# Linear attention's levels in five visits instead of nine, through a second pair of buffers and the head transposes' banks

### What does this kernel compute?

```python
def second_block(x, norm1_g, w_in, ...):
    h = rms_norm_2(x, norm1_g[l])
    proj = jnp.einsum('bsd,de->bse', h, w_in[l])
    p_attn, p_q, p_k, p_v, p_r, p_a, p_gate = jnp.split(proj, _IN_OFFSETS, axis=-1)
    qkv = p_attn.reshape(b, s, 3, N_ATTN_HEADS, ATTN_HEAD_DIM)
    o_attn = dilated_attention(qkv[:, :, 0], qkv[:, :, 1], qkv[:, :, 2], attn_q_norm_g[l], attn_k_norm_g[l])
    gate_logits = (p_a @ gla_gate_up[l] + gla_gate_bias[l]).astype(jnp.float32)
    log_a = jax.nn.log_sigmoid(gate_logits) / GLA_TAU
    o_gla = gated_linear_attention(p_q, p_k, p_v, log_a)     # reshaped to 4 heads, 128 wide keys, 256 wide values
    ...

def gated_linear_attention(q, k, v, log_a):                  # S_t = diag(a_t) S_{t-1} + k_t^T v_t, o_t = q_t S_t
    ...
        bcum = jnp.cumsum(at, axis=2)
        diff = bcum[:, :, :, None, :] - bcum[:, :, None, :, :]
        decay = jnp.exp(jnp.where(causal, diff, -jnp.inf))
        attn = jnp.einsum('bhtk,bhsk,bhtsk->bhts', qt, kt, decay)
        o_intra = jnp.einsum('bhts,bhsv->bhtv', attn, vt)
    ...
```

### Which lines change?

Visit 1 computes levels 0 and 8, visit 3 levels 1 and 2, visit 5 levels 3 and 4, visit 7 levels 5 and 6, visit 8 level 7. The first level of a visit goes into bank 4 (and 5), the second into banks 6 and 7, which the head transposes use. Levels alternate between two pairs of scaled buffers; VectorE still writes one level's pair in each of the visits 1 to 8. A visit's takes stand where the single take stood. The transposes of heads now wait (`gla_taken`) for the takes of all levels of earlier visits, and the second level of a visit waits (`att_T`) for the copies of the heads out of banks 6 and 7. The second key buffer lies where the dilated attention's masks (`dil`) lie, so these are loaded after all nine levels, and with them the weight slabs from `M_R + 2` on, which stand behind them in the queue. The wait for `x_added` ahead of slab `M_IN2 + 5` goes. `r_row` moves.

```diff
--- before.py
+++ after.py
@@ -58,6 +58,10 @@
 
 FAR = 1e30
 LEVELS = 7
+
+
+LEVEL_VISITS = {1: ((0, 4), (LEVELS + 1, 6)), 3: ((1, 4), (2, 6)), 5: ((3, 4), (4, 6)), 7: ((5, 4), (6, 6)), 8: ((7, 4),)}
+TAKEN_BEFORE = {t: sum(len(v) for at, v in LEVEL_VISITS.items() if at < t) for t in range(12)}
 
 
 VEC = {}
@@ -309,7 +313,7 @@
 
         gain0 = area(17600, KT)
         xT = area(17600 + KT, KT, TOKENS)
-        r_row = area(2048, TOKENS)
+        r_row = area(12160, TOKENS)
         warm = area(4096, TOKENS)
         angle = area(25280, 2, TT, 48)
         turns = area(25472, 2, TT, 48)
@@ -330,6 +334,7 @@
         gqk = area(0, 2, TT, 512)
         qe = area(0, GH, TOKENS)
         ke = area(1024, GH, TOKENS)
+        level_qk = ((qe, ke), (area(2048, GH, TOKENS), area(24864, GH, TOKENS)))
         soft = area(2048, GH * TOKENS)
         gv = area(3072, TT, GH * GV)
         gqT = area(5120, GH, TOKENS)
@@ -455,9 +460,11 @@
             sp.dma_start(levels, consts[:, C_LEVEL:C_END].rearrange("p (l c) -> p l c", c=P)).then_inc(s.levels_in, 16)
             for m in range(M_IN2 + 1, M_IN2 + 5):
                 load(m)
-            sp.wait_ge(s.x_added, 1)
+            for m in range(M_IN2 + 5, M_R + 2):
+                load(m)
+            sp.wait_ge(s.gla_level, LEVELS + 2)
             sp.dma_start(dil, consts[:, C_DIL:C_LEVEL].rearrange("p (a c) -> p a c", a=TT)).then_inc(s.dil_in, 16)
-            for m in range(M_IN2 + 5, M_FF2):
+            for m in range(M_R + 2, M_FF2):
                 load(m)
 
 
@@ -1033,32 +1040,32 @@
                     pe.wait_ge(s.gla_kT, 1)
                 else:
                     pe.wait_ge(s.att_T, nth)
+                pe.wait_ge(s.gla_taken, TAKEN_BEFORE[t + 2])
                 turn_tiles(4, lambda a, k: a_tok[:, t % 3, a, k * P:(k + 1) * P], s.att_turned, (6, 7))
 
 
 
-            def level(t):
-                q_, k_ = (gqT, gkT) if t == 8 else (qe, ke)
-                pe.wait_ge(s.gla_qe, min(t + 1, 8))
-                if t == 0:
-                    pe.wait_ge(s.row_taken, 1)
-                else:
-                    pe.wait_ge(s.gla_taken, t)
+            def level(t, first):
+
+
+                q_, k_ = (gqT, gkT) if t == LEVELS + 1 else level_qk[t % 2]
+                if t <= LEVELS:
+                    pe.wait_ge(s.gla_qe, t + 1)
                 for hd in range(GH):
                     if t == 0:
-                        ins = nc.tensor.matmul(bank[:, 4, hd * P:(hd + 1) * P], k_[:, hd, 0:P], q_[:, hd, P:2 * P],
+                        ins = nc.tensor.matmul(bank[:, first, hd * P:(hd + 1) * P], k_[:, hd, 0:P], q_[:, hd, P:2 * P],
                                                start=True, stop=True)
                     else:
                         for a in range(TT):
                             at, half = (hd % 2 * 2 + a) * P, P // 2
                             if t == 1:
-                                ins = nc.tensor.matmul(bank[0:half, 4 + hd // 2, at + half:at + P],
+                                ins = nc.tensor.matmul(bank[0:half, first + hd // 2, at + half:at + P],
                                                        k_[:, hd, a * P:a * P + half], q_[:, hd, a * P + half:(a + 1) * P],
                                                        start=True, stop=True)
                                 continue
                             for e in range(2):
                                 c = a * P + e * half
-                                ins = nc.tensor.matmul(bank[e * half:(e + 1) * half, 4 + hd // 2,
+                                ins = nc.tensor.matmul(bank[e * half:(e + 1) * half, first + hd // 2,
                                                             at + e * half:at + (e + 1) * half],
                                                        k_[:, hd, c:c + half], q_[:, hd, c:c + half],
                                                        start=True, stop=True)
@@ -1071,8 +1078,14 @@
                 if 2 <= t < 3 * AG + 2 and (t - 2) % 3 < 2:
                     turn_heads(t - 2)
                 chunk_rows(n2 + 18 + 4 * t, C_ATT + t, 512, tokens, halves=(2, 3))
-                if 1 <= t <= 9:
-                    level(t - 1)
+                for nth, (lv, first) in enumerate(LEVEL_VISITS.get(t, ())):
+                    if nth == 0:
+                        pe.wait_ge(s.row_taken, 1)
+                        if t > 1:
+                            pe.wait_ge(s.gla_taken, TAKEN_BEFORE[t])
+                    if first == 6 and t > 1:
+                        pe.wait_ge(s.att_T, 2 * ((t - 2) // 3) + min((t - 2) % 3 + 1, 2))
+                    level(lv, first)
 
             pe.wait_ge(s.gla_taken, 9)
             pe.wait_ge(s.att_T, 2 * AG)
@@ -2282,8 +2295,9 @@
                 n = n2 + 18 + 4 * t
                 if 1 <= t <= LEVELS + 1:
                     dve.wait_ge(s.gla_e, t)
-                    nc.vector.tensor_tensor(flat(qe), flat(gqT), z, ALU.mult)
-                    nc.vector.tensor_tensor(flat(ke), flat(gkT), z, ALU.mult).then_inc(s.gla_qe, 1)
+                    q_, k_ = level_qk[(t - 1) % 2]
+                    nc.vector.tensor_tensor(flat(q_), flat(gqT), z, ALU.mult)
+                    nc.vector.tensor_tensor(flat(k_), flat(gkT), z, ALU.mult).then_inc(s.gla_qe, 1)
                 lo(n + 4, n + 5)
                 if 1 <= t <= 3 * AG and (t - 1) % 3 < 2:
                     over_rms(t - 1)
@@ -2305,15 +2319,17 @@
                     v = st[:, 48:64]
                     root_guess(v, v, heads_newton[:, 0], heads_newton[:, 1]).then_inc(s.root_guessed, 1)
 
-                if 1 <= t <= 9:
-                    dve.wait_ge(s.gla_level, t)
-                if t == 1:
-                    nc.vector.tensor_copy(flat(g_cross), bank[:, 4, :]).then_inc(s.gla_taken, 1)
-                elif 2 <= t <= 9:
-                    lv = LEVELS if t == 9 else LEVELS - t + 1
-                    mask = levels[:, lv:lv + 1, :].bitcast(I32).to_broadcast([P, 8, P])
+                for nth, (lv, first) in enumerate(LEVEL_VISITS.get(t, ())):
+                    dve.wait_ge(s.gla_level, TAKEN_BEFORE[t] + nth + 1)
+                    if nth > 0:
+                        dve.wait_ge(s.gla_taken, TAKEN_BEFORE[t] + nth)
+                    if lv == 0:
+                        nc.vector.tensor_copy(flat(g_cross), bank[:, first, :]).then_inc(s.gla_taken, 1)
+                        continue
+                    at = LEVELS if lv > LEVELS else LEVELS - lv
+                    mask = levels[:, at:at + 1, :].bitcast(I32).to_broadcast([P, 8, P])
                     nc.vector.copy_predicated(g_in.rearrange("p h a t -> p (h a) t"), mask,
-                                              bank[:, 4:6, :].rearrange("p b (n t) -> p (b n) t", t=P)).then_inc(
+                                              bank[:, first:first + 2, :].rearrange("p b (n t) -> p (b n) t", t=P)).then_inc(
                                                   s.gla_taken, 1)
 
             def att_norm(u):
```

### What does the profiler show before the change?

How to read it: one execution, slowest core, us unless ns; L and a number is a source line. 1 busy time by engine, 2 the same in 40 slices (tenths; PEclk the granted TensorE clock), 3 DMA queues, 4 the chain that set the end, 5 groups by cost and what they waited for, 6 DMA issues and landing times.

```text
span 806.5 us, 12641 instructions
## 1 busy us (share of the span) xinstructions
PE 801.7 (99%) x4892; PEld 692.2 (86%) x4892; DVE 589.0 (73%) x908; ACT 473.9 (59%) x700; POOL 42.6 (5%) x88
## 2 busy tenths in 40 slices
PE   9999999999999999999999999999999999999998
PEld 8877889888888888888888888999998888888886
DVE  6885799987788888577988863686577755566654
ACT  6876456656656666877565655655844744444442
POOL 0000000000000000003342510100000000000000
DMA  9943345565555653744454553334464556655551
GB/s 328 357 164 106 105 138 177 172 217 186 190 186 195 207 214 129 265 157 157 162 194 155 171 189 125 105 106 130 134 207 157 177 190 208 202 176 194 169 196 52
DMA packets 90351, 142.08 MB, mean 176 GB/s; under 512 B 3840, under 2 KB 56768, under 8 KB 90176
## 3 DMA queue, kind: packets, MB, share of 16 engines
q1 hardware_dynamic: 89728, 140.38, 52.1%
q10 hardware_dynamic: 576, 1.05, 0.4%
HBM read 140.37 MB, written 1.05 MB: 175 GB/s over the span
## 4 chain that ended last, share of the span: by engine, by line
PE 96%; DVE 2%; DMA 1%; SPq 1%; issue 0%
PE bank L511 22%; PE bank L512 21%; PE bank L513 21%; PE bank L600 14%; PE bank L605 8%; PE bank L382 4%; PE bank L1125 1%; PE bank L1148 1%; DMA vec<-in_vectors 1%; PE bank L1061 1%; PE bank L584 1%; DVE w_lo L1798 1%; SPq L413 0%; PE bank L587 0%; PE bank L742 0%; PE bank L1085 0%
## 5 line engine op out<-in xcount | busy, mean ns | idle before, releaser
L1798 DVE TENSOR_TENSOR w_lo<-raw,w_hi 128x1024 fp32r<-128x1024 f32 (+1 forms) x254 | 302.0, 1215 | 58.4 <-ACT w_hi L1275 57.9
L1275 ACT CAST w_hi<-raw 128x1024 fp32r<-128x1024 f32 (+1 forms) x254 | 260.1, 1046 | 106.6 <-PE bank L513 103.9
L511 PE MATMUL bank<-w_hi,h_both 128*128 128x512 f32 (+1 forms) x336 | 133.5, 397 | 0.3 <-DVE w_lo L1868 0.2
L512 PE MATMUL bank<-w_lo,h_both 128*128 128x512 f32 (+1 forms) x336 | 130.4, 388 | 0.0
L513 PE MATMUL bank<-w_hi,h_both 128*128 128x512 f32 (+1 forms) x336 | 130.4, 388 | 0.0
L600 PE MATMUL bank<-a_both,w_hi 128*128 128x512 f32 x512 | 121.5, 389 | 0.0
L600 PEld LDWEIGHTS bank<-a_both,w_hi 128*128 128x128 f32 x512 | 95.5, 188 | 19.4
L511 PE MATMUL bank<-w_hi,a_both 128*128 128x512 f32 (+1 forms) x270 | 106.4, 394 | 0.0
L512 PE MATMUL bank<-w_lo,a_both 128*128 128x512 f32 (+1 forms) x270 | 104.9, 388 | 0.0
L513 PE MATMUL bank<-w_hi,a_both 128*128 128x512 f32 (+1 forms) x270 | 104.8, 388 | 0.0
L511 PEld LDWEIGHTS bank<-w_hi,h_both 128*128 128x128 f32 x336 | 63.3, 188 | 15.1 <-issue 2.6
(11 more groups left out here) (238 smaller groups left out, 1062.6 us busy)
## 6 DMA issues: line engine op xcount, KB each, us to landing
raw<-in_w_in SPq DMA_DIRECT2D x45, 1024.0 KB, 5.0
raw<-in_w_up SPq DMA_DIRECT2D x22, 1024.0 KB, 5.0
raw<-in_w_ff_up SPq DMA_DIRECT2D x16, 1024.0 KB, 5.5
raw<-in_w_ff_down SPq DMA_DIRECT2D x16, 1024.0 KB, 4.8
raw<-in_w_down SPq DMA_DIRECT2D x11, 1024.0 KB, 5.1
raw<-in_w_out SPq DMA_DIRECT2D x8, 1024.0 KB, 4.9
raw<-in_w_gla_branch SPq DMA_DIRECT2D x4, 1024.0 KB, 5.0
raw<-in_w_attn_branch SPq DMA_DIRECT2D x2, 1024.0 KB, 4.9
```

The lines of the kernel that those rows point to most:

```text
L511: nc.tensor.matmul(dst, l_hi, r_hi, start=start, stop=False)
L512: nc.tensor.matmul(dst, l_hi, r_lo, start=False, stop=False)
L1275: nc.scalar.copy(dst, raw_half(m % RAW, half, size, cols)).then_inc(s.hi_done, 1)
L1798: nc.vector.tensor_tensor(dst, raw_half(n // 2 % RAW, n % 2, size, cols), h, ALU.subtract).then_inc(s.lo_done, 1)
```

### How fast was the old version?

| | before |
|---|---|
| median time of 3 runs (lowest to highest) | 808.25 us (808.04 to 808.31) |
| profiled execution: its own time | 808.25 us |
| profiled execution: span | 806.5 us |
| PE (TensorE) busy | 801.7 us, 99% |
| DVE (VectorE) busy | 589.0 us, 73% |
| ACT (ScalarE) busy | 473.9 us, 59% |
| POOL (GpSimd) busy | 42.6 us, 5% |
| chain that ended last, by engine | PE 96%, DVE 2%, DMA 1%, SPq 1% |
| granted TensorE clock | 1.00 |

### Did it help?

The edit cost 1.0% of the run time.

| | before | after |
|---|---|---|
| median time (lowest to highest) | 808.28 us (808.04 to 808.36, 4 runs) | 816.75 us (816.59 to 816.94, 4 runs) |
| ratio to before, 95% interval | | 1.0105 (1.0092 to 1.0118) |
| profiled execution: its own time | 808.25 us | 816.80 us |
| profiled execution: span | 806.5 us | 815.0 us |
| PE busy | 801.7 us | 802.8 us |

What follows compares the result with a forecast made beforehand. The prediction took TensorE, busy 99% of the span, to bound the stretch. Waits of 8.9 us less 1 us from saved interruptions gave 7.9 us of loss, so 816.0 us, with a range of 812.0 to 818.5.

Steps and rivals of the forecast that it cites:

- TensorE bounds the stretch: In the projection stretch: TensorE is busy 99% of the span, so any new wait of it is paid in full.
- The three waits: Head transposes in visits 2, 6 and 8 wait for VectorE's takes: 2.5, 2.5 and 3.9 us, 8.9 us less 1 gained.
- The third wait's term: Visit 8: takes end near 462.4 us, TensorE comes near 458.5, so its transposes wait 3.9 us.
- the first wait would not cover the others: Between visits 2, 6 and 8: TensorE sets VectorE's place anew, so each wait comes back.
- The forecast's way to the other side: First wait, below 1 us, lets VectorE catch up; the other two vanish: 807.6 us; chance of faster 0.04.
- Four saved interruptions of the projection: Four of nine interruptions of the projection by levels go, each worth 0.2, perhaps 0.3 us, together about 1 us gained.
- Nothing for the weight slabs that are now loaded later: Later weight slabs have a whole chunk of time to arrive, so nothing was counted for them.

### Why was the prediction right?

The main cause, shown: the change makes the transposes of attention heads wait for VectorE's takes of the levels that now share their banks, and VectorE, which works in order, has those takes several microseconds behind TensorE. Three waits cost 2.6, 2.0 and 3.3 us, and TensorE ran at half clock behind the third for another 1.7 us. Adding such waits alone to the kernel before made it 816.59 us; keeping all of the change but taking the levels earlier in VectorE's list, so that no transpose waits for them, brought it back to 807.98 us, where before had 808.10.

The forecast was 7.9 us of loss, from waits of 8.9 us less 1 us gained; the measured 8.5 us is 7.9 us of waits and 1.7 us of half clock less 1.05 us gained. The mechanism was right, and that the sum came so near was in part luck, since two errors offset each other.

- **That TensorE bounds the stretch and pays every new wait in full** held. The shift of the matmuls behind the loop, 8.57 us, is the shift of the end, 8.5 us.
- **The three waits, 2.5, 2.5 and 3.9 us by forecast,** stand in the three visits named (2, 6 and 8), with 2.6, 2.0 and 3.3 us: 7.9 for 8.9. The places were read from the order of VectorE's list and the times of the takes before. The second and third came out smaller, for one reason at least: VectorE got from its sum of squares to the takes 0.9 us sooner than before. In visits 4 and 6 it takes no level any more, so GpSimd's root steps start together with VectorE's products and low halves of the next visit; four steps get through in 1.1 us each, where before one stood for 4.6 us. VectorE has the roots back 8.9 us after the start of its sum of squares instead of 9.8.
- **The third wait's term has a slip besides:** the forecast counted one more level ahead of TensorE at visit 6, but not at visit 8, where one more (level 8) has been computed too. It put TensorE at 458.5 us, 0.3 us earlier than in the kernel before; without the waits it would have come 0.2 us later (458.77 + 1.27 - 3 x 0.35 = 458.99). That is 0.5 us of wait too much, if VectorE is held in its place. VectorE's place follows TensorE's, so the traces don't split the 0.6 us between forecast (3.9) and measured (3.3) further.
- **That the first wait would not cover the others** held: between the waits VectorE's sum of squares waits for a chunk that TensorE has finished and that ScalarE has copied out and squared, so its lag is set anew. The timeline of DVE in the kernel after has it 1.09 us idle between the second wait and the third (L1665 is the squaring):

```profile
448.74 1.22 DVE L2316 TENSOR_REDUCE stats<-arena 128x16 f32<-128x1024 f32 x1 [1.09 <-ACT arena L1665]
```

  With waits alone added to the kernel before there were three again, of 2.34, 1.90 and 2.19 us idle. The forecast's way to the other side, that the first wait lets VectorE catch up, did not come about.
- **Four saved interruptions of the projection, at 0.2 to 0.3 us each, for 1 us together,** gave 1.05 us, but by other parts. The 0.2 us were the first matmul's 0.43 us less 0.23, and in the timeline that matmul delays the next by 0.1 us only. What was gained is three pairs at 0.35 us each and nothing for the pair of levels 0 and 8, whose matmuls have different shapes (128x128 and 128x64). The Trainium skill, "TensorEngine Tiling (Array Packing)", Key Properties, says that changing the tiling mode drains TensorE. The trace agrees as far as it goes: a pair of one shape saves 0.35 us, and a pair of two shapes, which changes shape as often as before, saves nothing; no run tried another order or measured a change of shape by itself.
- **Nothing for the weight slabs that are now loaded later** held: with the loads alone moved in the kernel before, the time was 808.24 us against 808.11.
- **What the forecast left out** is the clock, 1.7 us at 0.50 behind a wait. It more than made up for the 1 us by which the waits were forecast too long; without it the sum would have been 6.85 us, not 8.5. The Trainium skill, "TensorE: Matmul & The Clock Gate", Part 1, says that "the default state is throttled, and activity releases the throttle", with 1.2 and 2.4 GHz as the two states; the trace agrees in both levels, 0.50 and 1.00 of the full clock. Which wait it follows could not be told from the profile before, nor from the length of the wait, as the section on the hardware shows.

### What carries over to other kernels?

When two uses are put on one bank or buffer, find the instruction that frees it in the list of the engine that frees it, and compare its time with the time at which the new user comes: an engine that is 73% busy can still be several microseconds behind where it counts. If it is, move that instruction forward in its list before sharing, and follow what it pushes back: here the two takes of visit 7, moved forward, put GpSimd's roots 2.7 us later and with them the take of visit 8, so that a wait of 2 us stood in visit 9; it went when that take was moved forward too. A gain of 0.35 us for each merged visit doesn't pay for one wait of 2 us, nor for the half clock that can follow it.

### What did the runs show of the hardware?

Waits of 1.9 to 3.1 us can bring the half clock, but not each does. TensorE stood idle 2.47, 1.86 and 3.11 us in the kernel after and fell to 0.50 behind the last only; with the takes of visit 7 moved forward it stood idle 2.47, 1.89 and 2.01 us and fell behind the second; with waits alone added to the kernel before it fell behind the first, of 2.34 us, and not behind 1.90 and 2.19 us. The same kernel does it in some executions and not in others: with the takes of visits 1, 5 and 7 moved forward, and one wait of 2.03 us left, three of eight executions had a mean clock of 0.998 and were 1.2 to 2.2 us slower than the others. In each of the four traces with a fall the clock was back at 1.00 after 3 to 4 us. What it cost, read from the starts behind it, was 1.67 us in the kernel after and 1.65 us with waits alone added.

GpSimd's small steps (128x16) took 0.2 us alone and while VectorE took a level. Beside two products and two low halves of VectorE, which stand back to back, they were slow in one of two ways: either one step stood for 4.6 us, or three or four in a row took 1.1 us each. The timeline of POOL in the kernel after has both:

```profile
412.06 0.22 POOL L506 TENSOR_TENSOR heads_newton<-heads_newton 128x16 f32<-128x16 f32 x1
412.35 4.58 POOL L507 TENSOR_TENSOR heads_newton<-heads_newton,stats 128x16 f32<-128x16 f32 x1
...
424.16 1.12 POOL L506 TENSOR_TENSOR heads_newton<-heads_newton 128x16 f32<-128x16 f32 x1 [6.64 <-DVE heads_newton L1819]
425.36 1.08 POOL L507 TENSOR_TENSOR heads_newton<-heads_newton,stats 128x16 f32<-128x16 f32 x1
```

The first product starts at 412.22 and at 423.99 us, so the slow steps start 0.13 and 0.17 us behind it. That doesn't tell the cases apart: with the takes of visits 1, 5 and 7 moved forward a step that stood for 4.55 us and one that took 1.12 us both started 0.16 us behind it. No run tested why the two cases differ.
